# One bank at a time instead of two: the order of the 64-row matmuls in the S5 kernel and output stages

## The chip, the cores and the metric

The kernel runs on one core of a Trainium2 chip. The time is the device time of one execution in microseconds (us). Three runs of the kernel before took 1298.88, 1295.48 and 1297.94 us, median 1297.94. TensorE does the matrix products, ScalarE the copies out of PSUM and the functions, VectorE and GpSimd the elementwise work; SyncE, ScalarE and GpSimd issue DMAs. PSUM has eight banks of 128 partitions x 512 fp32; the kernel calls it `bank`.

## The reference

One decoder layer for a prompt of 512 tokens and 8 sample tokens that share the weights (520 token columns in all):

```
xn = RMSNorm(x); proj = xn @ w_in
h  = x + W_o( sum_b sigmoid(gate_b) * P_b(branch_b) )    # dilated attention, S5 state space, cross-attention
h  = h + HMoE(RMSNorm(h)); y = RMSNorm_final(h)          # 32 experts, top-2 inside the best group
```

The change is in branch 1, the S5 layer. Its 32 channel groups of 16 channels have one complex state of 64 numbers each:

```
bu = B u;  s_t = a * s_(t-1) + bu_t                      # complex, per group, 64 states
y  = Re(C s) + D u
```

The kernel computes it in chunks of 8 time steps. Inside a chunk the output is a product with a 128 x 128 block Toeplitz matrix (8 steps x 16 channels) whose blocks are C a^k B; the state that enters the chunk adds a product with C a^(k+1). Both products with C sum over the 64 states, real and imaginary parts apart.

## The kernel before

All work sits in one SBUF arena. Each engine has its own program, written out by hand in order, and the engines wait for each other on semaphores; there is no scheduler. TensorE's program runs through these stages:

- column sums for RMSNorm (line 587), then 26 projection tiles (`x_tiles`, line 598), each 16 matmuls of 128 x 128 weights against 260 columns. The weights stream in through a ring of two tiles (`in_w_stream`, issued by SyncE at line 384, each when the tile before it in the ring is done).
- after tile 12: 32 transposes of `ba` (line 622), then **the kernel stage** (line 634), whose results `kern` are the blocks C a^k B. VectorE builds the Toeplitz matrices `toep` from them (lines 1410 and 1413), and GpSimd, which has to keep off `brep` until the stage is over, clears and fills `ucomb` in the same memory (lines 503 to 511).
- ten more projection tiles, then transposes and products that bring the inputs and the chunk states (lines 646, 653, 663). VectorE scans the states over the 64 chunks (lines 1428 to 1431) and writes `sprev`, while TensorE does the last 4 projection tiles and 8 tiles of memory keys and values (line 675).
- **the output stage** (lines 686 and 693), which makes the outputs y of all chunks, 72 rows at a time (64 chunks and 8 samples); ScalarE copies them to `ytok` (line 1108), and TensorE transposes them back (line 703) when all of these copies are done (`jobfree` at `E_Y`).
- key and value transposes, the GLU, attention with the gate tiles (line 743), cross-attention, the decode step, the output projection (lines 907, 940), the router, and then the 32 experts (lines 988, 1010), whose weights SyncE loads in a ring of its own (`in_w`, 2 MB each).

A "job" is one PSUM bank out of banks 4 to 7. `Jobs.take_pe` gives TensorE the next of the four, and makes it wait until ScalarE has copied out what lay there four jobs ago; `then_inc(s["job"], 1)` on the last matmul of a bank tells ScalarE to copy it.

In both changed stages a state index j stands for two channel groups: the even one has its 64 states in partitions 0 to 63, the odd one in partitions 64 to 127. So a matmul over one group's states uses 64 of TensorE's 128 rows, the upper or the lower half. The kernel stage has 64 such matmuls (4 `j4` x 4 `q` x real and imaginary x even and odd), each with 128 weight columns and 128 streamed columns. The output stage has 64 too, with 72 weight columns, beside 32 matmuls of all 128 rows (`uch` against `toep`). An fp32 matmul leaves two rows of each kind in the trace (a weight load and a pass, twice), so 64 matmuls are the 128 records of line 634.

Of the kernel before, what the change touches and what calls it, by code (L numbers as in the profile page):

```python
# [32 lines left out]
P = 128  # L33
# [12 lines left out]
CH = 8  # L46
NCH = SEQ // CH
YC = NCH + NB
# [57 lines left out]
def build(nc, t):  # L106

    with ExitStack() as ctx:
# [7 lines left out]
        def sem(name):  # L116
            return ctx.enter_context(nc.semaphore(name))
# [11 lines left out]
        def at(kb, *dims):  # L129

            return view(int(round(kb * KB)), dims)
# [11 lines left out]
        c, o = {}, 0  # L143
# [24 lines left out]
        cw = at(S5, 2, NJ, CH + 1, SCH)  # L168
        state_in = at(S5 + 18, 2, NJ, P)
        toep = at(S5 + 34, 2, NJ, P)  # L170
        ctmp = [at(S5 + 34, NJ * (CH + 1) * SCH), at(S5 + 43, NJ * (CH + 1) * SCH)]
        ba = at(S5 + 52, 2, NJ, CH, SCH)
        brep = at(S5 + 68, 2, NJ, CH, SCH)
# [7 lines left out]
        uch = at(S5 + 52, SG, XC)  # L181
        xst = at(S5 + 68, 2, NJ, XC)
        stmp = [at(S5 + 78 + 4 * i, NJ * (NCH - 1)) for i in range(4)]
        sprev = at(S5 + 18, 2, NJ, YC)
# [117 lines left out]
        s = {n: sem("s_" + n) for n in names + ("held",)}  # L302
# [272 lines left out]
        def _(pe):  # L575
# [8 lines left out]
            for k in range(KT):  # L584
                pe.wait_ge(s["sq"], k + 1)
                for h in range(2):
                    last = pe.matmul(bank[:, 4 + h, 0:HALF], ones, sq[:, k, h * HALF:(h + 1) * HALF],
                                     start=k == 0, stop=k == KT - 1)
# [18 lines left out]
            for k in range(KT):  # L607
                pe.wait_ge(s["sq"], KT + k + 1)
                last = pe.matmul(bank[:, 6, 0:MEM], ones, sqm[:, k, :], start=k == 0, stop=k == KT - 1)
# [4 lines left out]
            jobs = Jobs()  # L614
# [3 lines left out]
            for ri in range(2):  # L618
                for j4 in range(NJ // 4):
                    b = jobs.take_pe(pe)  # L620
                    for q in range(4):
                        last = pe.transpose(b[:, q * P:(q + 1) * P], ba[:, ri, j4 * 4 + q], ident)
# [2 lines left out]
            pe.wait_ge(s["cplx"], 2)  # L625

            for j4 in range(NJ // 4):
                halves = (jobs.take_pe(pe), jobs.take_pe(pe))
                for q in range(4):
                    j = j4 * 4 + q  # L630
                    for ri in range(2):
                        for odd in range(2):
                            o = 64 * odd
                            last = pe.matmul(halves[odd][:, q * P:(q + 1) * P], brep[o:o + 64, ri, j],
                                             cw[o:o + 64, ri, j, 0:CH, :], start=ri == 0, stop=ri == 1)
                            if q == 3 and ri == 1:
                                last.then_inc(s["job"], 1)
            x_tiles(N_EARLY, T_MQ - N_EARLY)


# [1 line left out]
            for ct in range(4):  # L642
                for k4 in range(2):
                    b = jobs.take_pe(pe)
                    for q in range(4):
                        last = pe.transpose(b[0:XC, q * P:(q + 1) * P], ucomb[:, ct, k4 * 4 + q, :], ident)
# [3 lines left out]
            for g0 in range(0, SG, 6):  # L650
                b = jobs.take_pe(pe)
                for g in range(g0, min(g0 + 6, SG)):
                    last = pe.transpose(b[:, (g - g0) * XC:(g - g0 + 1) * XC], utok[0:XC, g],
                                        ident[0:XC, 0:XC])
# [3 lines left out]
            for ri in range(2):  # L658
                for j0 in range(0, NJ, 6):
                    b = jobs.take_pe(pe)  # L660
                    for j in range(j0, min(j0 + 6, NJ)):
                        for o in (0, 64):
                            last = pe.matmul(b[o:o + 64, (j - j0) * XC:(j - j0 + 1) * XC],
                                             state_in[:, ri, j, o:o + 64], uch[:, 2 * j + o // 64, :],
                                             start=True, stop=True, skip_group_check=True)
# [4 lines left out]
            with pe.Fori(0, N_MEMT // 2) as i2:  # L670
                for u in range(2):
                    pe.wait_ge(s[f"win{u}"], i2 * 16 + 16 * (N_PROJ // 2 + 1))
                    pe.wait_ge(s["evac"], i2 * 2 + (N_PROJ + u + 1))
                    for k in range(KT):
                        last = pe.matmul(bank[:, 2 * u, 0:MEM], ring[u][:, k, :], memn[:, k, :],  # L675
                                         start=k == 0, stop=k == KT - 1)
# [2 lines left out]
            pe.wait_ge(s["toep"], CH)  # L679
            pe.wait_ge(s["sprev"], 3)  # L680
            for j4 in range(NJ // 4):
                halves = (jobs.take_pe(pe), jobs.take_pe(pe))
                for odd in range(2):
                    for q in range(4):
                        j = j4 * 4 + q
                        pe.matmul(halves[odd][0:YC, q * P:(q + 1) * P], uch[:, 2 * j + odd, 0:YC],
                                  toep[:, odd, j, :], start=q == 0, stop=False, skip_group_check=True)
                for q in range(4):
                    j = j4 * 4 + q
                    for ri in range(2):  # L690
                        for odd in range(2):
                            o = 64 * odd
                            last = pe.matmul(halves[odd][0:YC, q * P:(q + 1) * P], sprev[o:o + 64, ri, j],
                                             cw[o:o + 64, ri, j, 1:CH + 1, :],
                                             start=False, stop=q == 3 and ri == 1, skip_group_check=True)
                            if q == 3 and ri == 1:
                                last.then_inc(s["job"], 1)
            pe.wait_ge(s["jobfree"], E_Y)
            for ct in range(4):
                for k4 in range(2):  # L700
                    b = jobs.take_pe(pe)
                    for q in range(4):
                        last = pe.transpose(b[:, q * YC:(q + 1) * YC], ytok[0:YC, k4 * 4 + q, ct * P:(ct + 1) * P],
                                            ident[0:YC, 0:YC])
                    last.then_inc(s["job"], 1)

            for g, kv, r in KV:
                b = jobs.take_pe(pe)
                for q in range(2):
                    last = pe.transpose(b[:, q * P:(q + 1) * P],  # L710
                                        proj[:, T_QKV + 6 * g + 2 + 2 * kv + q, r * P:(r + 1) * P], ident)
                last.then_inc(s["job"], 1)
            for g in range(NG):
                b = jobs.take_pe(pe)
                for q in range(4):
                    last = pe.transpose(b[0:NB, q * P:(q + 1) * P], proj[:, T_QKV + 6 * g + 2 + q, SEQ:TOK], ident)
                last.then_inc(s["job"], 1)
            for kv in (1, 0):
                for m in range(2):
                    b = jobs.take_pe(pe)  # L720
                    for q in range(4):
                        last = pe.transpose(b[:, q * P:(q + 1) * P], mkv[:, 4 * kv + q, m * P:(m + 1) * P], ident)
# [5 lines left out]
            for ct in range(4):  # L728
                for h in range(2):
                    b = jobs.take_pe(pe)  # L730
                    for k in range(4):
                        last = pe.matmul(b[:, 0:HALF], w_glu[:, k, ct * P:(ct + 1) * P],  # L732
                                         zcol[:, k, h * HALF:(h + 1) * HALF], start=k == 0, stop=k == 3)
# [30 lines left out]
            for it in range(NCLS * NH):  # L764
# [4 lines left out]
                for q in range(6):  # L769
                    last = pe.transpose(bank[:, 4 + q // 4, q % 4 * P:(q % 4 + 1) * P], pr[:, q * P:(q + 1) * P],  # L770
                                        ident)
# [5 lines left out]
                o = 64 * (h % 2)  # L777
                for q in range(6):
                    g, kt = (0, q) if q < 4 else (q - 3, r)
                    last = pe.matmul(bank[o:o + 64, 6, 0:P], v_rows[:, g, kt, h * DH:(h + 1) * DH],  # L780
                                     prT[:, q * P:(q + 1) * P], start=q == 0, stop=q == 5)
# [15 lines left out]
            for pair in range(NCLS * MH // 2):  # L797
                its = (2 * pair, 2 * pair + 1)
                gate_tile(NCLS * NH + pair)
                for it in its:  # L800
                    pe.wait_ge(s["mpn"], it + 1)
                    wait_from(pe, s["mptc"], it - 1)
                    for q in range(2):
                        last = pe.transpose(bank[:, 4 + it % 2, q * P:(q + 1) * P],
                                            pm[it % 2][:, q * P:(q + 1) * P], ident)
# [4 lines left out]
                for it in its:  # L810
# [3 lines left out]
                    for q in range(2):  # L814
                        last = pe.matmul(bank[:, 6 + it % 2, 0:P], mv_rows[:, q, h * MD:(h + 1) * MD],
                                         pmT[it % 2][:, q * P:(q + 1) * P], start=q == 0, stop=q == 1)
# [44 lines left out]
            for q in range(2):  # L861
                last = pe.transpose(bank[:, 5, q * P:(q + 1) * P], dm[:, q * P:(q + 1) * P], ident)
# [3 lines left out]
            for g in range(NG):  # L866
                for hh in range(2):
                    pe.matmul(bank[32 * hh:32 * hh + 32, 6, 0:P], dpn[0:NB, g, 32 * hh:32 * hh + 32],
                              kv_dec[0:NB, g, 1, hh * P:(hh + 1) * P], start=g == 0, stop=False,
                              skip_group_check=True)  # L870
            for b in range(NB):
                i = b % NSLOT
                pe.wait_ge(vdec[i], 64 * (b // NSLOT + 1))
                for g in range(NG):
                    for hh in range(2):
# [3 lines left out]
                                  stop=b == NB - 1 and g == NG - 1, skip_group_check=True)  # L879
                for q in range(2):  # L880
                    for h in range(MH):
                        last = pe.matmul(bank[32 * h:32 * h + 32, 7, 0:P], dmpv[:, q, h, b:32 * NB:NB],
                                         slot_mv[i][:, q, h * MD:(h + 1) * MD], start=b == 0 and q == 0,
                                         stop=b == NB - 1 and q == 1, skip_group_check=True)
# [17 lines left out]
            for j in range(KT):  # L902
                for i, (w, src, nk) in enumerate(((w_att, attT, 2), (w_mem, memT, 4))):
                    wait_from(pe, s["Pfree"], 2 * (j - 1) + i + 1 if j else 0)
                    for k in range(nk):
                        for h in range(2):
                            last = pe.matmul(bank[:, 4 * i + h, 0:HALF], w[:, k, j * P:(j + 1) * P],  # L907
                                             src[:, k, h * HALF:(h + 1) * HALF], start=k == 0, stop=k == nk - 1)
# [23 lines left out]
            for T in range(NT):  # L932
# [5 lines left out]
                for half, k in order:  # L938
                    o = 64 * half if T == NT - 1 else 0
                    last = pe.matmul(bank[o:o + ROWS[T], 2 * (T % 2) + half, :],  # L940
                                     gates[:, k, T * P:T * P + ROWS[T]],
                                     w_o[k // 4][:, k % 4, half * 512:(half + 1) * 512],
                                     start=k == 0, stop=k == KT - 1)
# [17 lines left out]
            with pe.Fori(0, n_p) as p:  # L961

                pe.wait_ge(s["hot"], p + 1)
                for q in range(2):
                    for k in range(2):
                        for T in range(NT):
                            last = pe.matmul(bank[64 * q:64 * q + CAP, 7, 0:NE // 2], hot[k][:, T, :],
                                             mtok[k][:, T, q:NE:2], start=k == 0 and T == 0,
                                             stop=k == 1 and T == NT - 1)
# [908 lines left out]
```

## Time and profile before

| | |
|---|---|
| median of 3 runs | 1297.94 us (1295.48 to 1298.88) |
| the profiled execution | 1298.88 us, of which the span of the trace is 1297.3 us |
| TensorE busy (matmul) | 1121.8 us, 86% of the span |
| TensorE weight loads | 801.9 us, 62% |
| VectorE, ScalarE, GpSimd | 27%, 15%, 7% |
| mean granted clock of TensorE | 0.947 |
| DMA | 339.63 MB, mean 262 GB/s |

The page cuts the span in 40 slices of 32.4 us. From slice 26 on (843 us) the DMA engines run at about 427 GB/s: that is the experts. Before that TensorE is the busy engine. The kernel stage lies in slice 3, the output stage in slice 8.

### The profile page before, as it was taken

How to read it: one execution, taken by the hardware profiler on the slowest of the kernel's cores; microseconds unless marked ns; L12 is line 12 of the kernel's file. 1: busy time of each engine (PE TensorE's matmuls, PEld its weight loads, DVE VectorE, ACT ScalarE, POOL GpSimd, SP SyncE). 2: the span in 40 equal slices, each digit the busy share in tenths (PEclk: the TensorE clock that was granted, in tenths of full speed). 3: DMA queues.
4: the chain of work that ended last, by engine and by line, in shares of the span. 5: the costliest groups of instructions: out<-in, count | busy, mean ns of one | idle time of the engine just before them, and what ended most of it. 6: DMA issues, size and time to landing. Idle time of an engine off the chain costs nothing.

```text
span 1297.3 us, 16594 instructions
## 1 busy us (share of the span) xinstructions
PE 1121.8 (86%) x6817; PEld 801.9 (62%) x6817; DVE 349.9 (27%) x691; ACT 200.6 (15%) x403; POOL 87.1 (7%) x118
## 2 busy tenths in 40 slices
PE   6999899989999999999999939988878777777880
PEld 5888788878888887877864535544444443444430
DVE  6763305911222223322432240110000010000006
ACT  1003003045222222250001200000000000000002
POOL 1013400002000000000000000000000000000003
PEclk9999999999999999999999959999898999999895
DMA  5671661333545456249333367999999999999975
GB/s 193 212 264 59 234 234 50 113 114 112 199 154 199 154 198 247 66 143 363 144 142 150 106 286 275 425 429 427 428 427 427 427 427 428 427 426 427 427 304 202
DMA packets 46098, 339.63 MB, mean 262 GB/s; under 512 B 6552, under 2 KB 9704, under 8 KB 31696
## 3 DMA queue, kind: packets, MB, share of 16 engines
q1 hardware_dynamic: 32176, 260.17, 50.2%
q0 software_dynamic: 7440, 64.36, 12.9%
q10 hardware_dynamic: 6416, 14.16, 2.9%
q8 instruction: 49, 0.80, 0.3%
q14 instruction: 17, 0.14, 0.0%
HBM read 322.41 MB, written 60.24 MB: 295 GB/s over the span
## 4 chain that ended last, share of the span: by engine, by line
PE 60%; DMA 30%; DVE 3%; ACT 3%; issue 1%; SPq 1%; ACTq 1%; POOL 0%; POOLq 0%; DVEq 0%
DMA arena<-in_w 26%; PE bank L598 14%; PE bank L743 13%; PE bank L988 6%; PE bank L940 5%; PE bank L1010 4%; PE bank L907 3%; PE bank L757 2%; PE bank L780 2%; PE bank L828 2%; DMA arena<-in_w_stream 2%; PE bank L675 1%; PE bank L732 1%; DMA arena<-in_xT 1%; ACT arena L1190 1%
## 5 line engine op out<-in xcount | busy, mean ns | idle before, releaser
L988 PE MATMUL bank<-arena 128*64 128x256 f32 x2048 | 263.5, 414 | 82.8 <-DMA arena<-in_w 81.0
L988 PEld LDWEIGHTS bank<-arena 128*64 128x64 f32 x2048 | 154.2, 144 | 183.3 <-DMA arena<-in_w 74.7
L598 PE MATMUL bank<-arena 128*128 128x260 f32 x832 | 186.0, 386 | 5.5 <-DMA arena<-in_w_stream 4.3
L598 PEld LDWEIGHTS bank<-arena 128*128 128x128 f32 x832 | 159.5, 192 | 31.2 <-issue 6.3
L743 PE MATMUL bank<-arena 128*128 128x260 f32 x768 | 173.9, 385 | 0.0
L743 PEld LDWEIGHTS bank<-arena 128*128 128x128 f32 x768 | 144.2, 190 | 23.6 <-issue 2.6
L1010 PE MATMUL bank<-arena 128*64 128x512 f32 x512 | 115.4, 592 | 1.1 <-DVE arena L1712 1.1
L1706 DVE TENSOR_TENSOR arena<-arena,bank 128x256 f32<-128x256 f32 x32 | 13.5, 422 | 334.8 <-ACT arena L1249 334.8
L1010 PEld LDWEIGHTS bank<-arena 128*64 128x64 f32 x512 | 36.7, 136 | 61.2 <-issue 54.7
L940 PE MATMUL bank<-arena 128*128 128x512 f32 (+1 forms) x160 | 64.3, 605 | 2.4 <-DVE arena L1574 2.4
L1249 ACT ACTIVATE arena<-bank 128x256 f32<-128x256 f32 x32 | 12.3, 383 | 342.5 <-PE bank L988 342.5
L554 POOL DMA_INDIRECT arena<-hn_dram,gather_rows x16 | 15.2, 952 | 680.6 <-PE bank L977 369.9
L940 PEld LDWEIGHTS bank<-arena 128*128 128x128 f32 (+1 forms) x160 | 26.1, 174 | 37.8 <-issue 37.7
L907 PE MATMUL bank<-arena 128*128 128x260 f32 x192 | 42.3, 383 | 0.9 <-DVE arena L1563 0.9
L1060 ACT ACTIVATE arena<-bank 128x520 f32 x26 | 15.7, 603 | 174.2 <-PE bank L598 174.2
L907 PEld LDWEIGHTS bank<-arena 128*128 128x128 f32 x192 | 36.4, 190 | 6.5 <-issue 1.0
L1469 DVE SCALAR_TENSOR_TENSOR arena<-arena,bank 128x512 f32<-128x512 f32 x16 | 11.0, 688 | 97.7 <-PE bank L757 97.7
L1699 DVE COPY arena<-bank 128x512 f32<-128x512 f32 x32 | 20.6, 685 | 56.9 <-PE bank L977 56.9
L1255 ACT ACTIVATE arena<-bank 128x512 f32<-128x512 f32 x32 | 19.1, 597 | 101.5 <-PE bank L1010 101.5
L1153 ACT ACTIVATE arena<-bank 128x520 f32<-128x520 f32 x24 | 14.5, 603 | 120.5 <-PE bank L743 120.5
L1521 DVE TENSOR_TENSOR arena<-arena,bank 128x520 f32<-128x520 f32 x24 | 16.6, 694 | 60.4 <-PE bank L828 31.0
L1354 DVE TENSOR_TENSOR arena<-arena 128x16 f32<-128x16 f32 (+6 forms) x24 | 13.0, 584 | 69.6 <-ACT arena L1095 69.2
(305 smaller groups left out, 1065.7 us busy)
## 6 DMA issues: line engine op xcount, KB each, us to landing
arena<-in_w SPq DMA_DIRECT2D x96, 2048.0 KB, 32.5
arena<-in_w_stream SPq DMA_DIRECT2D x58, 512.0 KB, 3.6
out_sample_swa_k<-in_cache_swa_k POOLq DMA_DIRECT2D x8, 2047.0 KB, 9.3
out_sample_swa_v<-in_cache_swa_v POOLq DMA_DIRECT2D x8, 2047.0 KB, 9.0
y_dram<-arena ACTq DMA_DIRECT2D x64, 128.0 KB, 8.6
arena<-in_cache_mem_v SPq DMA_DIRECT2D x8, 512.0 KB, 6.7
arena<-in_w_o SPq DMA_DIRECT2D x2, 2048.0 KB, 10.0
out_sample_swa_k<-in_cache_swa_k POOLq DMA_DIRECT2D x8, 511.0 KB, 5.3
```

Source lines behind the costliest of these rows:

```text
L598: last = pe.matmul(bank[:, 2 * u + h, 0:HALF], ring[u][:, k, :], x[:, k, h * HALF:(h + 1) * HALF], start=k == 0, stop=k == KT - 1)
L743: last = pe.matmul(bank[:, h, 0:HALF], ring[n % 2][:, k, :], xn[:, k, h * HALF:(h + 1) * HALF], start=k == 0, stop=k == KT - 1)
L757: last = pe.matmul(out, proj[o:o + 64, T_QKV + 6 * g + q, r * P:(r + 1) * P], keys, start=True, stop=True)
L780: last = pe.matmul(bank[o:o + 64, 6, 0:P], v_rows[:, g, kt, h * DH:(h + 1) * DH], prT[:, q * P:(q + 1) * P], start=q == 0, stop=q == 5)
L828: last = pe.matmul(bank[:, SSM_BANK[j] + h, 0:HALF], w_ssm[:, k, j * P:(j + 1) * P], ssmT[:, k, h * HALF:(h + 1) * HALF], start=k == 0, st ...
L907: last = pe.matmul(bank[:, 4 * i + h, 0:HALF], w[:, k, j * P:(j + 1) * P], src[:, k, h * HALF:(h + 1) * HALF], start=k == 0, stop=k == nk - 1)
L940: last = pe.matmul(bank[o:o + ROWS[T], 2 * (T % 2) + half, :], gates[:, k, T * P:T * P + ROWS[T]], w_o[k // 4][:, k % 4, half * 512:(half ...
L988: last = pe.matmul(bank[64 * q:64 * q + CAP, 2 + u, part * FE // 2:(part + 1) * FE // 2], xgT[e // 2 % 2][:, k, 64 * u:64 * u + CAP], w[:, ...
L1010: last = pe.matmul(bank[64 * q:64 * q + CAP, 6 + u, :], hT[u][:, j, par_ * CAP:(par_ + 1) * CAP], w2[i][:, j, par_, q * 512:(q + 1) * 512] ...
L1255: act.activation(y_sb[v], bank[:, 6 + u, :], ACT.Copy).then_inc(s["yc"], 1)
L1521: return TT(g, g, bank[:, b0:b0 + 2, 0:HALF], ALU.mult)
L1699: dve.tensor_copy(xgT[pair % 2][:, 4 * half:4 * half + 4, :].rearrange("p a b -> p (a b)"), bank[:, half, :]).then_inc(s["xc"], 1)
```

## The change

Both stages are written so that one bank is finished before the next is taken. Before, two banks were taken at a time, one for the even groups and one for the odd ones, and the two halves' matmuls came in turn. In the output stage the matmul with `toep` also moves: before, eight of them ran first (one `start` for each bank, the rest adding to it), then sixteen with `sprev`; now each quarter of a bank gets its `toep` matmul with a start of its own, and its two `sprev` matmuls right behind it. The number, the shapes and the operands of the matmuls stay as they are. The lines of VectorE and ScalarE are not changed; only their numbers shift.

```diff
@@ the kernel stage
             for j4 in range(NJ // 4):
-                halves = (jobs.take_pe(pe), jobs.take_pe(pe))
-                for q in range(4):
-                    j = j4 * 4 + q
-                    for ri in range(2):
-                        for odd in range(2):
-                            o = 64 * odd
-                            last = pe.matmul(halves[odd][:, q * P:(q + 1) * P], brep[o:o + 64, ri, j],
+                for odd in range(2):
+                    b = jobs.take_pe(pe)
+                    o = 64 * odd
+                    for q in range(4):
+                        j = j4 * 4 + q
+                        for ri in range(2):
+                            last = pe.matmul(b[:, q * P:(q + 1) * P], brep[o:o + 64, ri, j],
                                              cw[o:o + 64, ri, j, 0:CH, :], start=ri == 0, stop=ri == 1)
-                            if q == 3 and ri == 1:
-                                last.then_inc(s["job"], 1)
+                    last.then_inc(s["job"], 1)
@@ the output stage
             for j4 in range(NJ // 4):
-                halves = (jobs.take_pe(pe), jobs.take_pe(pe))
                 for odd in range(2):
+                    b = jobs.take_pe(pe)
+                    o = 64 * odd
                     for q in range(4):
                         j = j4 * 4 + q
-                        pe.matmul(halves[odd][0:YC, q * P:(q + 1) * P], uch[:, 2 * j + odd, 0:YC],
-                                  toep[:, odd, j, :], start=q == 0, stop=False, skip_group_check=True)
-                for q in range(4):
-                    j = j4 * 4 + q
-                    for ri in range(2):
-                        for odd in range(2):
-                            o = 64 * odd
-                            last = pe.matmul(halves[odd][0:YC, q * P:(q + 1) * P], sprev[o:o + 64, ri, j],
-                                             cw[o:o + 64, ri, j, 1:CH + 1, :],
-                                             start=False, stop=q == 3 and ri == 1, skip_group_check=True)
-                            if q == 3 and ri == 1:
-                                last.then_inc(s["job"], 1)
+                        out = b[0:YC, q * P:(q + 1) * P]
+                        pe.matmul(out, uch[:, 2 * j + odd, 0:YC], toep[:, odd, j, :], start=True, stop=False)
+                        for ri in range(2):
+                            last = pe.matmul(out, sprev[o:o + 64, ri, j], cw[o:o + 64, ri, j, 1:CH + 1, :],
+                                             start=False, stop=ri == 1)
+                    last.then_inc(s["job"], 1)
```

TensorE's program in the kernel stage, before: `L634` is the matmul, 128x128 the output's partitions and columns, `s_jobfree` ScalarE's count of copied banks, `s_cplx` VectorE's word that `brep` and `cw` are there.

```order
L634 MATMUL bank<-arena 128x128 [waits s_jobfree,s_cplx]
L634 MATMUL bank<-arena 128x128 x15
L634 MATMUL bank<-arena 128x128 [waits s_jobfree]
L634 MATMUL bank<-arena 128x128 x15
L634 MATMUL bank<-arena 128x128 [waits s_jobfree]
```

The same place in the changed kernel:

```order
L634 MATMUL bank<-arena 128x128 [waits s_jobfree,s_cplx]
L634 MATMUL bank<-arena 128x128 x7
L634 MATMUL bank<-arena 128x128 [waits s_jobfree]
L634 MATMUL bank<-arena 128x128 x7
L634 MATMUL bank<-arena 128x128 [waits s_jobfree]
```

The wait for a bank stands before every eight matmuls instead of every sixteen. What these rows can't show is the half: before, of the sixteen, each odd one used partitions 0 to 63 and each even one 64 to 127; now all eight of a bank use the same half.

TensorE's program in the output stage, before (`L686` the matmul with `toep`, all 128 rows; `L693` the one with `sprev`, 64 rows; `s_sprev` and `s_toep` are VectorE's):

```order
L686 MATMUL bank<-arena 72x128 [waits s_jobfree,s_sprev,s_toep]
L686 MATMUL bank<-arena 72x128 x7
L693 MATMUL bank<-arena 72x128 x16
L686 MATMUL bank<-arena 72x128 [waits s_jobfree]
L686 MATMUL bank<-arena 72x128 x7
L693 MATMUL bank<-arena 72x128 x16
```

And the first bank and the start of the second in the changed kernel, where `L687` is the matmul with `toep` and `L689` the one with `sprev`:

```order
L687 MATMUL bank<-arena 72x128 [waits s_jobfree,s_sprev,s_toep]
L689 MATMUL bank<-arena 72x128 x2
L687 MATMUL bank<-arena 72x128
L689 MATMUL bank<-arena 72x128 x2
L687 MATMUL bank<-arena 72x128
L689 MATMUL bank<-arena 72x128 x2
L687 MATMUL bank<-arena 72x128
L689 MATMUL bank<-arena 72x128 x2
L687 MATMUL bank<-arena 72x128 [waits s_jobfree]
L689 MATMUL bank<-arena 72x128 x2
```

The runs of 8 and 16 have become runs of 1 and 2: between matmuls of 128 rows and of 64 rows TensorE changed 7 times inside the stage, and changes 63 times now; to both comes the change that leads out of it.

## Rows read from the trace of the kernel before

**Rows 1.** The page, part 1 (busy time) and two lines of part 2.

```profile
PE 1121.8 (86%) x6817; PEld 801.9 (62%) x6817; DVE 349.9 (27%) x691; ACT 200.6 (15%) x403; POOL 87.1 (7%) x118
...
PE   6999899989999999999999939988878777777880
...
DMA  5671661333545456249333367999999999999975
```

**Rows 2.** The page, part 4: the chain that ended last, by engine and line.

```profile
PE 60%; DMA 30%; DVE 3%; ACT 3%; issue 1%; SPq 1%; ACTq 1%; POOL 0%; POOLq 0%; DVEq 0%
DMA arena<-in_w 26%; PE bank L598 14%; PE bank L743 13%; PE bank L988 6%; PE bank L940 5%; PE bank L1010 4%; PE bank L907 3%; PE bank L757 2%; PE bank L780 2%; PE bank L828 2%; DMA arena<-in_w_stream 2%; PE bank L675 1%; PE bank L732 1%; DMA arena<-in_xT 1%; ACT arena L1190 1%
```

**Rows 3.** TensorE's waits: who for whom, us in total, times, longest.

```profile
PE bank L988 <- DMA arena<-in_w: 81.0, 42, 4.5
...
PE bank L598 <- DMA arena<-in_w_stream: 4.3, 1, 4.3
```

**Rows 4.** Groups by form: shapes, count, busy us, mean ns, idle before.

```profile
L757 PEld LDWEIGHTS bank<-arena 64*128 64x128 f32 x96 | 14.3, 187 | 11.2 <-issue 10.2 <-ACT arena L1147 1.0
...
L634 PEld LDWEIGHTS bank<-arena 64*128 64x128 f32 x128 | 7.3, 188 | 0.5 <-issue 0.5
L686 PEld LDWEIGHTS bank<-arena 128*72 128x72 f32 x64 | 7.0, 143 | 0.6 <-issue 0.5
L693 PEld LDWEIGHTS bank<-arena 64*72 64x72 f32 x128 | 6.9, 140 | 0.7 <-issue 0.7
```

**Rows 5.** Timelines of stretches inside one group: start us, us, engine, line, count.

```profile
111.45 6.70 PEld L634 LDWEIGHTS bank<-arena 64*128 64x128 f32 x118
...
271.07 1.45 PEld L686 LDWEIGHTS bank<-arena 128*72 128x72 f32 x13
...
269.17 1.46 PEld L693 LDWEIGHTS bank<-arena 64*72 64x72 f32 x26
```

**Rows 6.** Timeline of one unit of attention scores (line 757, 64 rows, no partner).

```profile
316.39 0.29 PEld L757 LDWEIGHTS bank<-arena 64*128 64x128 f32 x2 [0.97 <-ACT arena L1147]
...
317.35 0.41 PEld L757 LDWEIGHTS bank<-arena 64*128 64x128 f32 x3 [0.24 <-issue]
```

**Rows 7.** Timeline of the kernel stage: its matmuls and the copies before it.

```profile
108.08 4.02 ACT L1070 ACTIVATE arena<-bank 128x512 f32<-128x512 f32 x8
...
111.27 7.42 PE L634 MATMUL bank<-arena 64*128 64x128 f32 x128 [0.34 <-ACT arena L1070]
```

**Rows 8.** Timeline of the output stage: one of its four rounds, the next, the last copies.

```profile
270.90 1.73 PEld L686 LDWEIGHTS bank<-arena 128*72 128x72 f32 x16 [0.16 <-issue]
...
272.80 1.74 PEld L693 LDWEIGHTS bank<-arena 64*72 64x72 f32 x32 [0.17 <-issue]
...
274.70 1.97 PE L686 MATMUL bank<-arena 128*72 128x128 f32 x16
...
282.39 1.08 ACT L1108 ACTIVATE arena<-bank 72x512 f32<-72x512 f32 x2 [2.72 <-PE bank L693]
```

**Rows 9.** Timeline between the stages: what waits for the first, what the second needs.

```profile
123.16 16.91 DVE L1413 SCALAR_TENSOR_TENSOR arena<-arena 128x3584 f32<-128x3584 f32 x7
...
140.45 0.20 POOL L511 COPY arena<-arena 128x32 f32<-128x32 f32 x1
...
158.24 37.78 PE L598 MATMUL bank<-arena 128*128 128x260 f32 x160 [4.29 <-DMA arena<-in_w_stream]
...
195.85 3.66 PE L646 MATMUL bank<-arena 128*80 128x128 f32 x32
...
260.94 0.27 DVE L1441 COPY arena<-arena 128x208 f32<-128x208 f32 x1
```

**Rows 10.** Busy us by stretch: PE, PEld, DVE, ACT, POOL; granted clock, DMA share, GB/s.

```profile
266.90:282.40 15.50, 15.46 (x194) 13.98 (x193) 0.00 (x0) 3.62 (x8) 1.65 (x3) 1.00 0.32 113
282.40:290.58 8.18, 4.18 (x40) 3.63 (x40) 2.77 (x4) 7.53 (x21) 0.54 (x1) 0.73 0.16 41
...
156.40:163.20 6.80, 4.96 (x12) 3.91 (x13) 0.00 (x0) 0.00 (x0) 0.00 (x0) 0.50 0.50 173
```

## The prediction

> **What bounds the kernel now.** I read the page's busy time first: TensorE 86%, no other engine above 27% [rows 1]. The chain that ended last agrees: 60% TensorE, 30% DMA, and nearly all of the DMA share is `in_w`, the experts' weights [rows 2]. The slices show where each rules: DMA stands at 9 tenths from slice 26, the experts; before that TensorE is at 9 nearly throughout. Then TensorE's waits: the 81.0 us for `in_w` belong to the experts, while between the two changed stages only one stands out, 4.3 us for the weight stream [rows 3]. Both stages lie in front of slice 26, in slices 3 and 8, so a microsecond more in TensorE's program there is a microsecond more for all that follows, unless something it waits for later swallows it. Last I read the timelines of the two stages [rows 5 to 8]: how far apart the passes start is what the change alters.
>
> **How fast 64-row passes go with a partner and without.** The trace gives each fp32 matmul as two weight loads and two passes. With n loads in a row, the step is (length of the row minus one load) / (n - 1); one load lasts 0.19 us with 128 columns and 0.14 with 72 [rows 4].
> - Kernel stage, halves in turn: 118 loads in 6.70 us gives (6.70 - 0.19) / 117 = 0.0556 us a pass [rows 5].
> - Output stage, halves in turn: (1.46 - 0.14) / 25 = 0.053 us a pass; all 128 rows: (1.45 - 0.14) / 12 = 0.109 us [rows 5].
> - Attention scores, 64 rows and always the same half: (0.41 - 0.19) / 2 = 0.11 us [rows 6].
>
> So a 64-row pass costs as much alone as a 128-row pass, and the half cost comes from two of them, in opposite halves, running at once. The change takes the partners apart.
>
> **The kernel stage.** 128 passes. Before: 64 pairs x 0.111 = 7.1 us (7.42 with the last pass's tail [rows 7]). After: 128 x 0.111 = 14.2 us. At the seven places where a bank ends and the next takes the other half, the last pass and the first may still run side by side; that gives back 0 to 0.11 each, and since their banks and halves differ as in a pair I take 0.07, 0.5 us in all. The first matmul waited until the sixth of ScalarE's eight copies (the stage takes two banks), 0.34 us idle; now it needs the fifth, one copy (4.02 / 8 = 0.50) earlier [rows 7], and starts 0.3 us sooner. Sum: 14.2 - 7.1 - 0.5 - 0.3 = **+6.3 us**. A copy of such a bank (about 0.5 us as well) stays far under the 1.8 us that a bank now takes, so no bank is late.
>
> Who else waits for it? GpSimd's `ucomb` (ready at 140.65) and VectorE's `toep` (ready at 140.1) are wanted by TensorE at 195.85 and later [rows 9], so their delay of about 6 us is covered by 55 us. They start at the stage's end as TensorE's next tiles do, so they keep their place beside these.
>
> **The output stage: lost partners.** A `j4` takes 274.70 - 270.90 = 3.80 us [rows 8], so the stage 15.2. In it are 16 full passes and 16 pairs, 32 x 0.109 = 3.49. The rest, 0.31 us, is what two changes between 128-row and 64-row passes cost, about 0.155 each. It is seen in the rows: before each group the loads stop for 0.16 or 0.17 us ("issue") [rows 8], longer than the 0.109 less 0.14 that they leave between them elsewhere, which is nothing. The stop before line 693 is no wait for a bank, as that line has none.
>
> After: for each quarter of a bank two full passes and four lone 64-row passes, 6 x 0.109 = 0.65 us. 32 of these: 20.9 us. **Lost partners: 20.9 - 4 x 3.49 = +6.9 us.**
>
> **The output stage: the changes between row counts.** They go from 8 to 64 (the last leads out of the stage). The added 56 x 0.155 = **+8.7 us**. Together a quarter takes 0.65 + 0.31 = 0.96 us, the stage 30.8. The bounds of this term: 0, if TensorE's queue gets the next loads in between when groups are so short, and 56 x 0.20 = 11.2, if the whole stop of 0.17 plus some more is paid each time. I take the rows' 0.155, measured in this very stage in both directions.
>
> The rule behind it, by the Trainium skill, "TensorEngine Tiling (Array Packing)", section "Key Properties": a change of tiling mode, not of the tile alone, drains TensorE. By that rule each of the 56 added changes pays and the term is 8.7 us; without it the term could be 0. The gaps of 0.16 and 0.17 us agree with it [rows 8].
>
> **The end of the output stage.** Line 703 waits for all copies. Before, the last two banks were done together, and two copies of 1.08 us in all stood between [rows 8]; now only one is left, so **-0.5 us**. VectorE's scan was ready at 261.2, TensorE came at 266.9 [rows 9, 10]: 5.7 us of slack, and the kernel stage's delay moves both alike, as the scan starts from TensorE's states. What follows (keys, GLU, attention, and the loads of the experts, issued when `merged` is done) hangs on TensorE's program and moves as a whole; the DMA-bound experts begin later by the same time.
>
> **The sum.** 6.3 + 6.9 + 8.7 - 0.5 = +21.4 us. Against the profiled execution, 1298.88 us (span 1297.3 and 1.6 around it), that is 1320.3. The median of the runs lies 0.94 below that execution, so **1319.3 us**, 1.6% slower. Its own range: the kernel stage 5.8 to 7.1, the rest of the output stage's steps within 1, and the phase of the half-clock stretches, which can shift against the work (3.4 us lost in the one at 156.4 to 163.2 [rows 10]), gives +18 to +25, 1316 to 1323.
>
> **Rivals.**
> - *The short groups cost no stop.* The term of 8.7 falls away: +12.7, 1310.6 us. For it: half of the stops of before stand ahead of a matmul that also waits for a bank. Against: the other half don't, and are as long [rows 8].
> - *The stream stall swallows part.* TensorE waits 4.29 us at 158.24 for a weight tile [rows 9], and the clock stands at 0.50 for 6.8 us right there [rows 10], 3.4 us lost. If the later start relative to the transfers emptied this, 7.7 us would come back: +13.7, 1311.6. Against: the transfers that collide with the stream are issued by GpSimd after `ucomb`, which moves with the stage.
> - *The clock falls in the output stage.* It stood at 1.00 through the stage, with TensorE busy 15.46 of 15.50 us, and averaged 0.73 over the stretch behind it that was half idle (4.18 of 8.18) [rows 10]. Now a third of each quarter is stops. At half speed the 192 steps cost 0.109 more each, +20.9 on top: 1340 us. Against: each stop is about 0.2 us at most, and the idle half of that later stretch lay in far longer waits.
> - *Weight loads of one half are not hidden.* If a load could not run beside a pass in its own half, each lone pass would pay it: by the second load after a stop 0.10 us at 128 columns (0.29 - 0.19 [rows 6]) and 0.06 at 72, so 12.8 + 7.7 on top, 1340 us as well. Against: line 757's step of 0.11 has no such part. The Trainium skill, "TensorE: Matmul & The Clock Gate", section "The mechanism", says that weight loads overlap passes in flight only where the row group differs. By that rule this case would come true; line 757's rows disagree with it.
> - *Not slower.* If the 0.055 us were what any 64-row pass costs whoever is beside it, and the stops were free, only the earlier hand-over of banks would be left: -0.3 - 0.5 = -0.8, 1297.1 us. It decides only where lone passes step at 0.055, and line 757 has them at 0.11.
>
> **How the numbers follow.** The forecast 0.73; no stop 0.10; stall swallowed 0.06; clock 0.05; loads exposed 0.03; not slower 0.03. The range takes in the forecast and the two rivals below it, 1309 to 1324; above it stand 0.08 and below 0.03, the rest is for the unexpected. A change can be told from none at about 0.3%, 3.9 us: all cases but the last lie beyond that, on the slower side. Slower 0.96, same 0.03, faster 0.01.
>
> **What the changed profile would show.** The loads of line 634 in one row of about 14 us instead of 7.25, still x128, step 0.11 (right), or 0.055 (the last rival). In the output stage a stop of 0.16 or so before every group of two and of four loads and a quarter of 0.96 us; 0.65 means no stops; 1.6 the clock, with PEclk under 1. One copy, 0.6 us, between its last pass and the transposes. Everything behind it 21 us later, with the waits for `in_w` still near 81 us. The 4.3 us wait for the stream should stand. A step of 0.11 in line 634 beside a total under +10 would mean that time is given back later, which would make the argument of the first part wrong.

## The result, and the profile after

The changed kernel takes 1318.21 us in the median of four runs (1312.02 to 1320.59), the kernel before in as many 1296.71: a ratio of 1.0157, 95% interval 1.0118 to 1.0198. A second set, shown below, gave 1.0161 (1.0133 to 1.0189), which of 1298.06 us is 20.9 us, with an interval of 17.3 to 24.5. The profiled execution of the changed kernel took 1315.88 us with a span of 1314.3.

The page of the changed kernel (span; busy time; granted clock; the chain by line):

```profile
span 1314.3 us, 16587 instructions
...
PE 1140.2 (87%) x6817; PEld 811.1 (62%) x6817; DVE 350.3 (27%) x691; ACT 201.5 (15%) x403; POOL 87.2 (7%) x118
...
PEclk9999999998999999999999958999998999999895
...
DMA arena<-in_w 26%; PE bank L598 14%; PE bank L737 13%; PE bank L982 6%; PE bank L934 5%; PE bank L1004 4%; PE bank L901 3%; DMA arena<-in_w_stream 2%; PE bank L751 2%; PE bank L774 2%; PE bank L822 2%; PE bank L689 1%; PE bank L674 1%; PE bank L726 1%; PE bank L634 1%
```

TensorE ran the same 6817 weight loads and passes as before [rows 1], and was busy 18 us longer; nobody else's busy time moved by a microsecond. Lines 634 and 689 are now in the chain [rows 2].

TensorE's waits in the changed kernel (us in total, times, longest):

```profile
PE bank L982 <- DMA arena<-in_w: 83.4, 43, 4.4
...
PE bank L598 <- DMA arena<-in_w_stream: 4.3, 1, 4.3
```

Both answer to [rows 3]: the wait for the experts' weights moved by 2.4 us and the wait for the weight stream stands as it was, so no later wait swallowed the loss.

Timeline of the kernel stage in the changed kernel (start us, us, engine, line, count, idle before):

```profile
106.73 3.63 PEld L622 LDWEIGHTS bank<-arena 128*128 128x128 f32 x32
...
110.53 11.99 PEld L634 LDWEIGHTS bank<-arena 64*128 64x128 f32 x128 [0.17 <-issue]
110.53 12.18 PE L634 MATMUL bank<-arena 64*128 64x128 f32 x128
112.62 0.60 ACT L1069 ACTIVATE arena<-bank 128x512 f32<-128x512 f32 x1 [0.84 <-PE bank L634]
114.06 0.60 ACT L1069 ACTIVATE arena<-bank 128x512 f32<-128x512 f32 x1 [0.85 <-PE bank L634]
...
112.42 0.97 PEld L634 LDWEIGHTS bank<-arena 64*128 64x128 f32 x8
...
122.64 7.53 PEld L598 LDWEIGHTS bank<-arena 128*128 128x128 f32 x35
```

The same 128 passes last 12.18 us instead of 7.42 [rows 7]. Inside a bank (the row of 0.97 us is a short stretch in the middle of the second bank) the step is (0.97 - 0.19) / 7 = 0.111 us, twice the 0.0556 of before [rows 5]. But a bank of 16 passes is done every 114.06 - 112.62 = 1.44 us, which is 13 steps and not 16. Two stretches of equal length show where the three steps went, the first across the change from the first bank to the second, the other inside the second bank:

```profile
111.86 0.52 PEld L634 LDWEIGHTS bank<-arena 64*128 64x128 f32 x7
...
112.42 0.52 PEld L634 LDWEIGHTS bank<-arena 64*128 64x128 f32 x4
```

Seven loads at the change against four inside the bank: (0.52 - 0.19) / 6 = 0.055 us a load against 0.11, so for three steps two passes start where elsewhere one does. The first bank isn't done sooner for it: its copy starts 112.62 - 110.53 = 2.09 us after the stage's first pass, which is 16 full steps (1.78) and the tail of the last pass. So the three extra passes belong to the second bank, and they start before the last three of the first bank, which stand ahead of them in the program. Against the last group ahead of the stage (line 622), the next projection tile starts 122.64 - 106.73 = 15.91 us later, where it was 118.61 - 107.05 = 11.56. The kernel stage costs **+4.4 us**: 4.8 in the passes, and 0.4 less idle ahead of them.

For that comparison, rows of the kernel before that were not shown yet (the transposes ahead of the kernel stage, the projection tile behind it, the first pass of the output stage, and the transposes behind it):

```profile
107.05 3.63 PEld L622 LDWEIGHTS bank<-arena 128*128 128x128 f32 x32
...
118.61 6.43 PEld L598 LDWEIGHTS bank<-arena 128*128 128x128 f32 x30
...
267.16 1.91 PE L686 MATMUL bank<-arena 128*72 128x128 f32 x16
...
283.52 2.32 PEld L703 LDWEIGHTS bank<-arena 72*128 72x128 f32 x32 [1.39 <-ACT arena L1108]
```

Timeline of the output stage in the changed kernel, its first pass, one quarter of a bank in the middle, and the end:

```profile
271.13 0.38 PE L687 MATMUL bank<-arena 128*72 128x128 f32 x2
...
279.07 0.42 PEld L689 LDWEIGHTS bank<-arena 64*72 64x72 f32 x4 [0.17 <-issue]
...
279.65 0.20 PEld L687 LDWEIGHTS bank<-arena 128*72 128x72 f32 x2 [0.17 <-issue]
...
280.02 0.42 PEld L689 LDWEIGHTS bank<-arena 64*72 64x72 f32 x4 [0.16 <-issue]
...
301.69 0.59 ACT L1102 ACTIVATE arena<-bank 72x512 f32<-72x512 f32 x1 [3.22 <-PE bank L689]
302.33 0.77 PEld L697 LDWEIGHTS bank<-arena 72*128 72x128 f32 x11 [0.92 <-ACT arena L1102]
```

Busy time of both stages in the changed kernel (stretch; length; PE, PEld, DVE, ACT, POOL; granted clock, DMA share, GB/s):

```profile
110.53:122.64 12.11, 12.11 (x129) 11.99 (x128) 0.00 (x0) 5.43 (x10) 0.00 (x0) 1.00 0.01 3
271.09:301.61 30.52, 30.52 (x193) 19.90 (x191) 0.00 (x0) 4.54 (x8) 1.65 (x3) 1.00 0.17 57
```

A quarter takes 280.02 - 279.07 = 0.95 us, with a stop of 0.16 or 0.17 us ahead of every group, where such a stop came eight times in the stage before [rows 8]. The loads are busy 19.9 of 30.5 us; before it was 13.98 of 15.50 [rows 10]. The clock stayed at 1.00. Behind the stage one copy of 0.59 us stands instead of two (1.08 [rows 8]). From the stage's first pass (267.16 before, 271.13 now) to the transposes it is 31.2 us instead of 16.4: **+14.8 us**. So the two stages cost 4.4 + 14.8 = 19.2 us.

### The profile page after: what moved, and what is told of

Same layout as the page of the kernel before. It is cut to its first block, busy times and chain, and to the rows that moved or that the text cites. A ratio compares the mean times of both kernels' runs of the same rounds, so it can differ in the third digit from the quotient of the medians.

```text
span 1314.3 us, 16587 instructions
## 1 busy us (share of the span) xinstructions
PE 1140.2 (87%) x6817; PEld 811.1 (62%) x6817; DVE 350.3 (27%) x691; ACT 201.5 (15%) x403; POOL 87.2 (7%) x118
## 4 chain that ended last, share of the span: by engine, by line
PE 61%; DMA 30%; DVE 4%; ACT 3%; issue 1%; SPq 1%; ACTq 1%; POOL 0%; DVEq 0%; POOLq 0%
DMA arena<-in_w 26%; PE bank L598 14%; PE bank L737 13%; PE bank L982 6%; PE bank L934 5%; PE bank L1004 4%; PE bank L901 3%; DMA arena<-in_w_stream 2%; PE bank L751 2%; PE bank L774 2%; PE bank L822 2%; PE bank L689 1%; PE bank L674 1%; PE bank L726 1%; PE bank L634 1%
## 5 line engine op out<-in xcount | busy, mean ns | idle before, releaser
L1147 ACT ACTIVATE arena<-bank 128x520 f32<-128x520 f32 x24 | 14.5, 604 | 120.4 <-PE bank L737 120.4
```

## The experiments

Each is the kernel before with one piece of it changed, unless said otherwise. Their stages repeat from run to run to the hundredth of a microsecond (the output stage 15.21 us as before and 30.52 changed; the kernel stage, from its first pass to that of the next tile, 7.34 and 12.11, or 7.42 and 12.18 with the tail of its last pass), so a stage is read from its trace; whole executions of one kernel lie up to 13 us apart (before: 1289.72 to 1302.91), so totals carry an interval.

**One stage at a time.** The edits are the two halves of the diff shown ahead of the prediction.

> Only the kernel stage (line 634) is written bank by bank; the output stage is as before. Theory A (lone passes cost 0.111 us each, and at each of the seven changes of half three passes still run side by side, as the trace of the changed kernel seems to show): the stage takes about 12.2 us instead of 7.4, TensorE reaches the next projection tile 4.6 us later, and the end comes 4 to 5 us later. Rival (one pass side by side at each change, as forecast): +6.3 us. Rival (the delay is swallowed by the wait for the weight stream at about 158 us): the stage longer, that wait of 4.3 us shorter, the end within 2 us.

Measured: a ratio of 1.0017 (0.9995 to 1.0039), medians 1300.88 against 1296.51. The stage in its trace:

```profile
111.16 12.18 PE L634 MATMUL bank<-arena 64*128 64x128 f32 x128
...
123.27 2.02 PE L598 MATMUL bank<-arena 128*128 128x260 f32 x8
```

The passes take what they take in the changed kernel. The ratio is +2.2 us, and its interval (-0.6 to +5.1 us) holds the stage's 4.4 and not the 6.3 of the forecast. The wait for the stream was 4.8 us, so it swallowed nothing.

> Only the output stage is changed; the kernel stage is as before. Theory A: a quarter of a bank takes 0.95 us, the stage about 30.5 instead of 15.2, and less the one copy that goes at its end the transposes behind it start 14.8 us later; the end +14.8 (13 to 17). Rival (the two stages' costs are not independent, the clock falls once both are changed): less than 13 us.

Measured: the stage 30.52 us and 31.20 to the transposes, exactly as in the changed kernel. So the stage itself does not depend on the other one. The total is less clear: its ratio of 1.0083 (1.0050 to 1.0115) is +10.8 us, from +6.5 to +14.9, while the medians, 1311.04 against 1296.51, lie 14.5 apart. The stage's 14.8 is at the upper edge of the interval, and the rival's "less than 13 us" lies within it, so the total doesn't refute that rival; only the stage in the trace does, with its clock at 1.00. With four runs of this kernel I take the stage's number.

**Which of the two costs of the output stage.** The first edit takes the partners away and leaves few changes of row count, the second keeps the partners and makes many.

```diff
                 for odd in range(2):
+                    b = jobs.take_pe(pe)
                     for q in range(4):
                         ... toep matmul into b (128 rows)
+                    for q in range(4):
+                        for ri in range(2):
+                            ... sprev matmul into b (64 rows, half odd)
```

> Output stage alone: one bank at a time, but in each bank first the four matmuls of 128 rows and then the eight of 64 rows. The partners are gone, the changes between row counts are 16 instead of 64 (8 before). Theory A (two separate costs, 6.9 us for the lost partners and 0.15 us for each change): 8 x (24 x 0.109 + 0.31) = 23.4 us, +8.2 in the stage, +7.7 at the transposes. Rival (the changed stage is slow for another reason, such as the start in every quarter or the bank by bank hand-over, and changes between row counts are free): about +6 us; rival (lone passes are all that counts): 30 us as in the changed kernel, +15.

```profile
267.25 1.09 PE L687 MATMUL bank<-arena 128*72 128x128 f32 x8
...
268.28 1.96 PE L692 MATMUL bank<-arena 64*72 64x128 f32 x16
270.17 1.09 PE L687 MATMUL bank<-arena 128*72 128x128 f32 x8
```

Measured: 270.17 - 267.25 = 2.92 us a bank, the stage 23.36 us, +8.15 (8.2 expected). The total's ratio is 1.0063 (1.0038 to 1.0088).

```diff
                 for q in range(4):
                     for odd in range(2):
-                        (all eight toep matmuls ahead of all sixteen sprev matmuls)
+                        ... toep matmul of this quarter, start=True
+                    for ri in range(2):
+                        for odd in range(2):
+                            ... sprev matmul of this quarter, halves in turn
```

> Output stage alone: two banks at a time and the halves in turn, as before, but by quarters: two matmuls of 128 rows, then four of 64 rows in two pairs, with a start of its own in each quarter. The partners stay, the changes between row counts are 32 instead of 8. Theory A: 14.0 + 32 x 0.155 = 18.9 us, +3.7 in the stage and at the transposes. Rival (changes cost nothing, only the partners count): 0. Rival (the own start in each quarter costs): more than +5.

```profile
270.67 0.66 PE L686 MATMUL bank<-arena 128*72 128x128 f32 x4
271.25 0.66 PE L691 MATMUL bank<-arena 64*72 64x128 f32 x8
271.84 0.66 PE L686 MATMUL bank<-arena 128*72 128x128 f32 x4
```

Measured: four full passes take as long as eight paired ones, a quarter of both banks 271.84 - 270.67 = 1.17 us, the stage 18.86 us, +3.65 (3.7 expected); the ratio is 1.0009 (0.9988 to 1.0029), so the total alone shows no loss, and 3.65 us lie at the upper end of its interval. The two runs separate the terms: 24 more changes for 3.65 us are **0.152 us for a change**. The eight more of the run before are then 1.2 of its 8.15 us, and **the lost partners 6.9 us**. This run also gave each quarter a start of its own. That it costs nothing follows from kernels without such starts, where a change has the same price: 0.155 us in the kernel before [rows 8], and 0.153 where four changes are taken away (below).

**How far two halves run side by side.** The kernel stage's banks took 13 steps instead of 16. These runs change how many matmuls stay in one half before the other gets its own. The three kernels of this part were executed once each, so their totals say nothing and only their stages are read.

```diff
-                    for ri in range(2):
-                        for odd in range(2):
+                    for odd in range(2):
+                        for ri in range(2):
                             ... the matmul as before (then_inc behind the last one of a bank)
```

> Kernel stage alone: two banks at a time, but runs of two matmuls (four passes) in one half before the other half gets its two, where before each single matmul (two passes) changed the half. Theory A (up to three passes of the new half run beside the last three of the old, so a run of n passes costs the larger of n - 3 and n / 2 steps): 32 runs x 2 x 0.111 = 7.1 us, nothing lost. Rival (one pass only overlaps at a change of half): 32 x 3 x 0.111 = 10.7 us, +3.6.

```profile
110.89 7.49 PE L634 MATMUL bank<-arena 64*128 64x128 f32 x128 [0.34 <-ACT arena L1070]
```

7.49 us against 7.42 before [rows 7]: runs of four passes lose nothing.

> Kernel stage alone: as the kernel with runs of two, with runs of four matmuls (eight passes). Theory A: 16 runs x 5 steps + 3 = 83 steps, 9.2 us, +2.1 over before. Rival (one pass overlaps): 16 x 7 + 1 = 113 steps, 12.5 us, +5.4.

```profile
111.17 9.44 PE L635 MATMUL bank<-arena 64*128 64x128 f32 x128 [0.34 <-ACT arena L1071]
```

9.44 us, +2.0: five steps a run of eight, as expected. With the sixteen of the changed kernel (12.18) three lengths follow one rule, and the rule of one pass, which the forecast used, falls at each. Why it is three passes no run here shows.

The same with 72 weight columns, in the output stage: the eight 64-row matmuls of one half, then those of the other, the 128-row matmuls as before.

> Output stage alone: in each of the four rounds the eight matmuls of 128 rows as before, then the eight of 64 rows of the one half, then the eight of the other. The changes between row counts stay at 8, the partners are lost except at one change of half in each round. Theory A: (16 + 32 - 3) x 0.109 + 0.31 = 5.2 us a round instead of 3.80, +5.7 in the stage, and one copy less (0.5) behind it. Rival (with 72 weight columns the overlap at a change of half is one pass): 5.4 us a round, +6.6. Rival (a change of half costs a stop like a change of row count): 5.9 us a round, +8.

```profile
273.13 1.97 PE L686 MATMUL bank<-arena 128*72 128x128 f32 x16
...
275.02 3.34 PE L693 MATMUL bank<-arena 64*72 64x128 f32 x32
...
278.29 1.97 PE L686 MATMUL bank<-arena 128*72 128x128 f32 x16
```

Measured: 278.29 - 273.13 = 5.16 us a round (5.2 expected, 5.4 and 5.9 by the rivals), 5.46 us more in the stage. A change of half costs no stop; only a change of row count does.

**Fewer changes than before.** Every second round runs its `sprev` matmuls first, so that neighbouring rounds meet in the same row count.

```diff
-                toep matmuls, then sprev matmuls, in all four rounds
+                for part in ((0, 1) if j4 % 2 == 0 else (1, 0)):    # 0 toep, 1 sprev; start on a bank's first matmul
```

> Output stage alone, halves in turn as before, but every second round does its 64-row matmuls first and its 128-row matmuls last, so that two rounds meet in the same row count: 4 changes between row counts instead of 8. Theory A: 4 x 0.155 = 0.6 us less in the stage (14.6 instead of 15.2), which a whole run can't tell from no change. Rival: the banks are not copied in time and a wait takes its place, 0 or slower.

```profile
268.89 3.72 PE L696 MATMUL bank<-arena 64*72 64x128 f32 x64
272.54 3.71 PE L693 MATMUL bank<-arena 128*72 128x128 f32 x32
276.18 3.72 PE L696 MATMUL bank<-arena 64*72 64x128 f32 x64
279.83 1.97 PE L693 MATMUL bank<-arena 128*72 128x128 f32 x16
```

The stage took 14.75 us, 0.46 less (three of the four changes that go lie inside it: 3 x 0.152), and 0.7 less to the transposes. The total's ratio, 0.9980 (0.9959 to 1.0001), can't be told from 1.

**The total again.**

> The changed kernel once more, with more runs, to tighten the total. The traces of the changed stages give +4.6 (kernel stage) and +14.8 (output stage with its end), so theory A expects a ratio of 1.015 (+19.4 us of about 1297). The forecast of +21.4 (a ratio of 1.0165) had the kernel stage 1.7 us too long; the first measurement, 1.0157, can't tell them apart.

1319.21 against 1298.06 us, ratio 1.0161 (1.0133 to 1.0189), +17.3 to +24.5 us. Both 19.2 and 21.4 lie within. The output stage was 30.52 us and the kernel stage 12.11 again.

**The wait for the stream.** In the traces of all these kernels the wait for a weight tile at about 158 us was between 1.4 and 5.0 us long, with a stretch at half clock behind it in most, whatever was changed. This edit of the kernel before tests its cause:

```diff
-            shift_caches(2, 4, N_EARLY + 2)
+            shift_caches(2, 4, N_EARLY + 3)
```

> The kernel before, with the third and fourth cache copies' DMAs (GpSimd, line 487) each held back one projection tile longer. The wait for the weight stream near 158 us was 1.4 to 5.0 us in the traces so far, with a stretch at half clock of 0 to 6.8 us behind it. Theory: the stream's tile is late because three copies start at once at 140.6 and two more follow within one tile each; spread out, the wait goes and the run gets 2 to 6 us faster, with less spread from run to run. Rival: the same bytes collide with the next tiles instead; no change.

Timeline of that kernel where the copies start:

```profile
140.34 0.50 POOL L487 DMA_DIRECT2D out_sample_swa_k<-in_cache_swa_k  x1
...
147.31 0.49 POOL L487 DMA_DIRECT2D out_sample_swa_k<-in_cache_swa_k  x1 [6.47 <-PE bank L598]
147.97 0.49 POOL L487 DMA_DIRECT2D out_sample_swa_k<-in_cache_swa_k  x1 [0.18 <-issue]
```

Busy time in the stretch where the wait used to be (columns as above):

```profile
156.00:170.00 14.00, 14.00 (x66) 12.13 (x65) 0.00 (x0) 1.21 (x2) 1.47 (x3) 1.00 0.72 265
```

One copy starts at 140 instead of three, TensorE is busy 14.00 of 14 us at full clock where it stood for 4.29 us and then ran 6.8 us at 0.50 [rows 9, 10], and the output stage begins at 259.2 instead of 267.2. The total's ratio is 0.9964 (0.9944 to 0.9984): 1292.61 us. Twelve runs of this kernel span 5.2 us where twenty of the kernel before, taken beside them, span 13.2, so the wait has a large part in the scatter of the totals. Of the 8.0 us, though, only 3.9 are left at the end of the profiled execution (span 1293.4 against 1297.3): they are whole at attention's scores (308.4 against 316.4), 5.8 are left at the output projection (line 907), and why they shrink is open.

> Both of the small gains together on the kernel before: rounds of the output stage that meet in the same row count, and the held-back copies. Theory: the stage as in the run with the first alone (14.75 us, 0.5 less than before, 0.7 less at the transposes), and the stream's wait gone; 3 to 7 us faster than before. Rival: only the 0.7 us.

1291.67 us, ratio 0.9956 (0.9939 to 0.9972), the stage 14.75 us. This is a version faster than both kernels; that the output stage's order adds to it shows in its trace only, as the two intervals overlap.

## Why the prediction was right, and where it was not

- **TensorE bounds this part and the loss goes through to the end.** Right: +18.7 us where attention's scores begin (316.4 before, 335.1 now), the stream's wait unchanged, the experts' wait up by 2.4 us.
- **A lone 64-row pass costs a full step.** Right, 0.111 us in the changed stage, the value read from line 757. The rival of exposed weight loads fell with it, as did the rival that nothing would be lost.
- **The output stage.** Right in both terms and in the sum: 6.9 and 8.7 us forecast, 6.9 and 56 x 0.152 = 8.5 by the experiments, 0.95 us a quarter for 0.96, 30.5 us in all for 30.8. The end gave back 0.5: forecast 0.5.
- **The clock.** It held at 1.00, though the loads stood for a third of the stage.
- **The kernel stage, +6.3 forecast, +4.4 measured.** The failed step is "at the seven places where a bank ends and the next takes the other half": I gave 0 to 0.11 us back for each, took 0.07, and had 0.5 us in all. 128 steps of 0.111 are 14.2 us, the stage lasted 12.1, so it was 0.3 us at each place. Three passes ran side by side there, not one. My bounds didn't hold it, since I had taken a pair for the whole of the overlap that TensorE can do. The start was 0.4 us earlier for 0.3.
- **The sum.** 21.4 us forecast; 19.2 us lie in the two stages; the ratios of the totals say 20.4 and 20.9 with intervals of 7 us and more. That the forecast lies nearer to the totals than the stages do is luck: 1.9 us too much for the kernel stage stand in for something that no stage shows. The 1.2 to 1.7 us between the stages and the totals could not be located. The two halves alone gave 1.0017 and 1.0083, together 1.0100, or 13 us, and the whole change 1.0157 and 1.0161: the totals don't add up, though the stages do. A second profiled execution of the changed kernel had a span of 1316.8 us, +19.5. The first pair shows the opposite sign (span +17.0), and between these two executions the mean clock moved from 0.947 to 0.951, which is 2 x (0.053 x 1297.3 - 0.049 x 1314.3) = 8.7 us less at half clock. I read the rest as that scatter; it isn't shown.
- **The stall rival.** It was right that the transfers move with the stage. But the 4.3 us that I treated as fixed is 1.4 to 5.0 from run to run and goes when the copies are spread out.

## What to carry to other kernels

Matmuls of 64 rows had their half price here only in company of the other half; let neither half run on for more than four passes (two fp32 matmuls; eight cost 2.0 us in this stage, and between four and eight nothing was run). Finishing a bank early was no reason to part them: what came behind these stages waited for all of their banks. Group matmuls by row count: each change between 128 and 64 rows costs 0.15 us here, as much as 1.4 passes of 128 columns, so an order that alternates within every quarter of a bank pays more for the changes than for the partners. Where a loop's whole runs scatter by 10 us and more, price an order change by the stage in the trace and only check it by the total.

## What the runs showed of the hardware that I had not expected

Passes of 64 rows in the other half start ahead of passes that stand before them in the program: at each change of half three of the new run beside the last three of the old one. A run of n passes cost the larger of n - 3 and n / 2 steps of 0.111 us, for n of 2, 4, 8 and 16 (7.42, 7.49, 9.44, 12.18 us for 128 fp32 passes with 128 weight columns; with 72 columns a round came out at 5.16 us for 5.2 by the same rule). The Trainium skill, "TensorE: Matmul & The Clock Gate", section "The mechanism", has matmuls start and end strictly in program order. By that rule a bank of sixteen would take 15 or 16 steps, 1.7 us or more; the copies 1.44 us apart disagree with it.
